# The first stage of a hybrid encoder block, with the order of TensorE's pieces in coarser groups

## What was changed

The order of TensorE's instructions inside the tile loop is changed, and nothing else: no instruction is added, removed or altered, and the order of all other engines is as before. Scores are issued for two heads at a time with two chunks of the 512-column bank between pairs; the eight chunks of the 256-column bank run in one piece; then the transposes of three heads of group a come together, and the 416-column bank goes in pairs of chunks, with the rest of the transposes, the attention products and the columns of x, q and k between them. Its last two chunks stand before the columns of k and the second attention product instead of after them.

```diff
--- before.py
+++ after.py
@@ -621,48 +621,30 @@
             for t in range(T):
                 a, b = 2 * (t - 2), 2 * (t - 2) + 1
                 product(t, 0, (0, 1))
-                scores(a, (0,))
-                product(t, 0, (2,))
-                scores(a, (1,))
+                scores(a, (0, 1))
                 rows_out(a - 1)
-                product(t, 0, (3,))
-                scores(a, (2,))
-                product(t, 0, (4,))
-                scores(a, (3,))
-                product(t, 0, (5,))
-                scores(b, (0,))
-                product(t, 0, (6,))
-                scores(b, (1,))
-                product(t, 0, (7,))
-                scores(b, (2,))
-                product(t, 1, (0, 1))
-                scores(b, (3,))
-                product(t, 1, (2, 3))
-                transposes(a, (0,))
-                product(t, 1, (4,))
-                transposes(a, (1,))
-                product(t, 1, (5,))
-                transposes(a, (2,))
-                product(t, 1, (6, 7))
+                product(t, 0, (2, 3))
+                scores(a, (2, 3))
+                product(t, 0, (4, 5))
+                scores(b, (0, 1))
+                product(t, 0, (6, 7))
+                scores(b, (2, 3))
+                product(t, 1, range(KC))
+                transposes(a, (0, 1, 2))
+                product(t, 2, (0, 1))
                 transposes(a, (3,))
-                product(t, 2, (0,))
                 x_columns(t + 1, 0)
-                product(t, 2, (1,))
-                transposes(b, (0,))
+                product(t, 2, (2, 3))
+                transposes(b, (0, 1))
                 attend(a)
-                product(t, 2, (2,))
-                transposes(b, (1,))
                 x_columns(t + 1, 1)
-                product(t, 2, (3,))
-                transposes(b, (2,))
+                product(t, 2, (4, 5))
+                transposes(b, (2, 3))
                 rows_out(a)
-                product(t, 2, (4,))
-                transposes(b, (3,))
                 q_columns(t)
-                product(t, 2, (5,))
+                product(t, 2, (6, 7))
                 k_columns(t)
                 attend(b)
-                product(t, 2, (6, 7))
             every = range(GA)
             scores(N - 4, (0, 1))
             rows_out(N - 5)
```

## The computation

```python
def window_gqa(q, k, v, sink, rel_bias):     # 8 query heads, 2 key heads, head size 64
    # each block of 128 queries attends to the 3 key blocks around it, |i-j| <= 128
    ...
    s = jnp.einsum('bnqhgd,bnkhd->bnhgqk', qb, kb) * scale + bias
    m = jnp.maximum(jnp.max(s, axis=-1, keepdims=True), sink_l)
    e = jnp.exp(s - m)
    denom = jnp.sum(e, axis=-1, keepdims=True) + jnp.exp(sink_l - m)
    o = jnp.einsum('bnhgqk,bnkhd->bnqhgd', e / denom, vb)

def reference(x, ...):                       # x is 1024 x 1024
    h = rms_norm(x, norm_mix_g)
    z = h @ w_in                             # 1024 x 1184
    ya = window_gqa(z[q], z[k], z[v], sink, rel_bias)
    yb = mla(z[c_q], z[c_kv], z[k_rope], ...)
    ...                                      # output projection, routed experts, embedding gate
```

## The kernel as it stood

| | |
|---|---|
| median of three runs | 1212.18 us |
| the profiled execution: its time, its span | 1214.19 us, 1212.1 us |
| TensorE matmul, weight load | 1044.2 us (86%), 873.9 us (72%) |
| VectorE, ScalarE, GpSimd | 738.8 us (61%), 709.3 us (59%), 229.2 us (19%) |
| granted TensorE clock, mean | 0.93 |

### Its profile

How to read it: one execution, slowest core, us unless ns; L and a number is a source line. 1 busy time by engine, 2 the same in 40 slices (tenths; PEclk the granted TensorE clock), 3 DMA queues, 4 the chain that set the end, 5 groups by cost and what they waited for, 6 DMA issues and landing times. The chain is left out here.

```text
span 1212.1 us, 16410 instructions
## 1 busy us (share of the span) xinstructions
PE 1044.2 (86%) x5483; PEld 873.9 (72%) x5483; DVE 738.8 (61%) x1148; ACT 709.3 (59%) x1219; POOL 229.2 (19%) x592
## 2 busy tenths in 40 slices
PE   7999997668999999993999855599999999956996
PEld 5888886556878888873878743487787787734884
DVE  6454555346676776754443367268888888735554
ACT  7556555356776777754432244357777777636654
POOL 3633331040202111000000044113122222110000
PEclk9999999678999999996999759799999999987998
DMA  8210000010000000008332278369999999929343
GB/s 285 88 32 27 27 15 9 18 44 1 1 1 19 1 17 1 18 1 292 127 139 105 87 286 315 124 220 396 377 379 396 377 393 380 390 54 346 123 141 120
DMA packets 80254, 186.94 MB, mean 154 GB/s; under 512 B 7182, under 2 KB 17433, under 8 KB 80194
## 3 DMA queue, kind: packets, MB, share of 16 engines
q1 hardware_dynamic: 74128, 169.30, 37.6%
q0 software_dynamic: 4608, 16.78, 5.4%
q10 hardware_dynamic: 1458, 0.11, 0.1%
HBM read 156.79 MB, written 31.47 MB: 155 GB/s over the span
## 5 line engine op out<-in xcount | busy, mean ns | idle before, releaser
L2121 DVE TENSOR_TENSOR ex_w_lo<-ex_raw,ex_w_hi 128x2048 fp32r<-128x2048 f32 x90 | 202.4, 2289 | 53.6 <-ACT ex_w_hi L2069 53.6
L2069 ACT ACTIVATE ex_w_hi<-ex_raw 128x2048 fp32r<-128x2048 f32 x90 | 167.8, 1907 | 12.0 <-PE ex_gp L2006 8.7
L1308 ACT ACTIVATE la_pt_hi<-la_turned 128x512 fp32r<-128x512 f32 x128 | 70.9, 595 | 49.6 <-PE la_turned L1190 48.7
L1444 DVE TENSOR_TENSOR la_pt_lo<-la_turned,la_pt_hi 128x512 fp32r<-128x512 f32 x128 | 82.4, 685 | 27.8 <-ACT la_pt_hi L1308 27.3
L1436 DVE TENSOR_REDUCE la_mx<-la_score 128x1 f32<-128x1024 f32 x64 | 77.6, 1213 | 4.2 <-PE la_score L1181 4.2
L1300 ACT ACTIVATE la_probs<-la_score,la_nm 128x1024 f32<-128x1024 f32 x64 | 71.6, 1119 | 8.1 <-DVE la_nm L1438 8.0
L1190 PE MATMUL la_turned<-ident,la_probs 128*128 128x128 f32 x512 | 70.6, 277 | 5.3 <-DVE la_qk_lo L1431 3.2
L1190 PEld LDWEIGHTS la_turned<-ident,la_probs 128*128 128x128 f32 x512 | 59.3, 144 | 17.4 <-DVE la_qk_lo L1431 6.7
L559 PE MATMUL mx_prod<-mx_w_hi,mx_xT_hi 128*128 128x512 f32 (+2 forms) x192 | 71.3, 371 | 0.0
L561 PE MATMUL mx_prod<-mx_w_hi,mx_xT_lo 128*128 128x512 f32 (+2 forms) x192 | 66.3, 345 | 0.0
L560 PE MATMUL mx_prod<-mx_w_lo,mx_xT_hi 128*128 128x512 f32 (+2 forms) x192 | 66.2, 345 | 0.0
(11 more groups left out here) (321 smaller groups left out, 2926.3 us busy)
## 6 DMA issues: line engine op xcount, KB each, us to landing
ex_raw<-in_w_e_gate_dram SPq DMA_DIRECT2D x32, 1024.0 KB, 12.2
ex_raw<-in_w_e_up_dram SPq DMA_DIRECT2D x32, 1024.0 KB, 12.7
ex_raw<-in_w_e_down_dram SPq DMA_DIRECT2D x32, 1024.0 KB, 11.9
mx_rows<-in_x_dram SPq DMA_DIRECT2D x8, 512.0 KB, 3.6
oq_rows<-y SPq DMA_DIRECT2D x8, 512.0 KB, 5.9
oq_w_raw<-in_w_out_dram SPq DMA_DIRECT2D x16, 256.0 KB, 9.0
op_res<-in_x_dram SPq DMA_DIRECT2D x8, 512.0 KB, 4.3
x_acc<-op_xo SPq DMA_DIRECT2D x8, 512.0 KB, 2.8
```

The costliest lines, as they stand in the source:

```text
L1308: act.activation(pt_hi[:, g % 2, 4 * b:4 * b + 4, j * P:(j + 1) * P], bank(u, b, last)[:, :].rearrange("p (k q) -> p k q", k=4), ACT.Copy) ...
L1444: dve.tensor_tensor(here(pt_lo), bank(u, b, last)[:, :].rearrange("p (k q) -> p k q", k=4), view32(here(pt_hi)), ALU.subtract).then_inc(lo ...
L2069: act.activation(w_hi[:, u, :], raw[:, u, :], ACT.Copy).then_inc(hi_ready[u], 1)
L2121: dve.tensor_tensor(w_lo[:, u, :], raw[:, u, :], view32(w_hi[:, u, :]), ALU.subtract).then_inc(lo_ready[u], 1)
```

## Forecast, written ahead of the run

The prediction took TensorE to bound tiles 2 to 7; 3.6 us from changeovers plus about 5 us net from waits made 8.6 us, taken as 8, giving 1204.2 us, range 1199.5 to 1210.0 us.

## On the chip

New time over old: 0.9902, so faster.

The changed kernel took 1199.16 us (median of four runs, 1198.79 to 1203.84) beside 1213.37 us (1211.74 to 1216.32) for the kernel before: ratio 0.9902, interval 0.9881 to 0.9923, so 11.9 us less by the ratio (9.3 to 14.4). The profiled executions differ by 10.4 us of span.

A forecast was written before the change was run, and what follows sets the result against it.

The forecast's parts named there:

- TensorE sets the pace in tiles 2 to 7: First stage: a tile takes about 26 us, TensorE always has work apart from short waits, and a barrier ends the stage.
- Changing over between banks and transposes costs 0.15 us each time, and four fewer give 3.6 us: Tile loop: entering and leaves of transposes fall from ten to six a tile, saving 0.6 us each, 3.6 us in six.
- Most of 10.3 us of waits go: TensorE's waits for scaled rows (6.2 us), low parts (2.8) and ScalarE's copy (1.3) were expected mostly to go.
- About 4 us come back through a later first transpose: ScalarE gets the first transposed head 1.4 us later; buffer waits of 0.5 to 0.8 us a tile return, 4 us.
- The far worse case: Late first transpose makes the ScalarE, VectorE and buffer chain the limiter: TensorE waits 2.4 us more a tile, time 1218 us.
- Score pairs cost nothing: Score pairs in the tile loop cost nothing, since the two chunks between them outlast VectorE's two passes.

## Review

### Why the prediction had the direction and most of the size right, and its two terms wrong

**The main cause.** The change makes the kernel faster because TensorE, which sets the pace in the first stage, no longer comes to three pieces of attention before ScalarE and VectorE have their inputs ready. In each tile of the kernel before, TensorE stood still 0.70 us ahead of the first attention product (for VectorE's last low part), 0.54 us ahead of and in the return to rows (for ScalarE's copy) and 0.92 us ahead of the second attention product (for VectorE's scaled rows): 2.16 us in a tile of 26.75 us. The new order of the 416-column bank puts other matmuls there. With that part of the change alone a tile took 24.44 us and the kernel 12.5 us less (ratio 0.9897); with the other part alone (score pairs, 256-column bank in one run, three heads' transposes together) a tile took 27.56 us and the kernel 4.0 us more (ratio 1.0033, interval 1.0005 to 1.0060), as the fourth head's transposes came 0.83 us late for want of a buffer. Both together took 24.95 us a tile and 11.9 us less (0.9902). A single move, the last two chunks of the 416-column bank ahead of the columns of k and the second attention product, gave 0.80 us a tile from the kernel before (ratio 0.9950), and its undoing in the changed kernel cost 0.83.

**TensorE sets the pace in tiles 2 to 7, and the gain goes through to the end.** Right. The first stage ends 10.5 us earlier, and from there to the end the two traces take 973.2 and 973.4 us.

**Changing over between banks and transposes costs 0.15 us each time, and four fewer give 3.6 us.** Wrong: it costs next to nothing, and there are three fewer, not four (ten blocks of transposes in a tile before, seven after). The prediction read the first bank matmul after transposes (0.28 us until the next, where 0.19 is usual) as a loss. But the bank matmul follows the last transpose in 0.03 us, where transposes follow one another in 0.109: the 0.09 us is the last transpose's own time, shown one instruction later. Counted so, a run of three transposes in the kernel before costs 0.33 us and a run of nine in the changed one 0.99, both 0.11 for each transpose: in the changed kernel the bank matmul starts 0.90 us after the first of nine transposes, which is 8 x 0.109 + 0.03. The kernels confirm it. With only the 416-column part changed a tile has nine blocks of transposes and gains 2.31 us, 0.15 more than the three waits; with the whole change it has seven and gains 1.80 us, 0.17 more than the waits won and lost. The two further blocks are worth 0.02 us, where the prediction counts 0.30.

**Most of 10.3 us of waits go.** The place was right, the size was not. The 10.3 us were read from a stretch that reaches behind the loop: about 2.5 us of them, two waits for scaled rows, belong to the attention of the last two tiles, whose order is not changed. Of the 7.9 us in the loop 0.4 stayed. And what went is more than the list shows. The list of waits counts idle time from the modelled end of the matmul before: at the second attention product 0.68 us. What the order could win is the distance between starts: 1.06 us before and 0.14 us after, so 0.92. With the same difference at the two other places the three waits were 2.16 us in each of tiles 3 to 6, and some 12.6 us in all six tiles. The Trainium skill says in "Perfetto Trace Analysis", Tensor Engine Instruction, that the end of a TensorE instruction in a profile is estimated from its size and not observed. The trace agrees: the two transposes of k are shown with 0.38 us, and the next matmul starts 0.14 us after the first of them.

**About 4 us come back through a later first transpose.** Right in mechanism and nearly in size. ScalarE starts on the first transposed head 12.68 us after the tile's start instead of 11.89, VectorE ends the last low part at 16.78 instead of 15.97, and TensorE waits 0.32 us at the columns of x and 0.21 us at the second head of b: 0.53 us in each of tiles 3 to 6, which would be 3.2 us in six. The far worse case that the prediction allowed for, 2.4 us more of waiting in a tile, did not come.

**Score pairs cost nothing.** Right: four score matmuls in a row go out 0.17 us apart, as two did, and no wait for VectorE stands among them in tiles 3 to 7. The first transposes come 12.10 us after the tile's start instead of 10.66, which the 1.43 us of bank matmuls newly ahead of them account for.

**The columns of k, which the prediction did not count.** The new order of the 416-column bank also made TensorE wait for the low part of k twice: 0.60 us from start to start at the first scores of tile 2, one reason why that tile gained only 0.3 us, and 0.58 us at the first scores behind the loop. The kernel with only that part changed has both waits as well. In the changed kernel:

```profile
44.95 0.38 PE L578 MATMUL mx_score<-mx_ka_hi,mx_qa 128*128 128x256 f32 x1 [0.44 <-DVE mx_ka_lo L899]
...
189.56 0.44 PE L578 MATMUL mx_score<-mx_ka_hi,mx_qa 128*128 128x384 f32 x1 [0.42 <-DVE mx_ka_lo L899]
```

**The sum.** The prediction added 3.6 us for changeovers and 5 us net from waits, all in the loop. The tiles of the loop gained 0.3 + 4 x 1.80 + 1.5 = 9.0 us, near the predicted 8.6, but by luck: the changeovers gave next to nothing, and the waits gave nearly all of it, 2.16 - 0.53 = 1.63 us in each of tiles 3 to 6. Another 1.7 us came in the attention behind the loop, which was not counted. Predicted were 8 us, and 11.9 (9.3 to 14.4) measured, so the forecast of the gain came out low, with its direction right. The predicted 1204.2 us (range 1199.5 to 1210.0) stands against 1199.16 us measured, just below the range, or 1200.3, inside it, if the ratio is laid on the 1212.18 us from which the prediction started.

### What to carry to other kernels

On an engine with in-order work that sets the pace, compare distances from start to start, not the listed idle times and not single steps behind a change of kind: a step that looks long may be the work of the instruction before it. Then ask of each piece what it waits for and how much independent work stands between its producer's start and it; move independent work to there, and keep first links of long chains through other engines early. Coarse groups are no gain by themselves: here the coarse half of the change lost 0.8 us a tile, and the half that put the bank's chunks between dependent pieces won 2.3.

### What the runs showed that was not expected

- The attention of the last two tiles has the same instructions in the same order in all kernels, and took 40.5 us before and 38.8 us after, from its first scores to its last matmul. The granted clock differs: 0.76 and 0.78 of full speed over it (the level goes between 1.2 and 2.4 GHz), after tiles 2 to 7 at full clock. With only the 416-column part and with only the last two chunks moved it was 39.8 us at 0.80, with only the scores and the 256-column part 40.6 at 0.76, and with the move undone 38.6 at 0.82. Two lines each of the kernel before and the changed one, the last tile and what follows it; the columns are the stretch, its length, busy times of TensorE, its weight loads, VectorE, ScalarE and GpSimd, the clock, DMA share and GB/s:

```profile
172.08:198.32 26.24, 24.43 (x147) 21.84 (x147) 13.11 (x40) 14.16 (x40) 6.91 (x30) 1.00 0.03 11
198.32:238.85 40.53, 27.75 (x133) 22.43 (x132) 19.55 (x72) 18.52 (x61) 6.95 (x30) 0.76 0.04 14
```

```profile
164.80:189.56 24.76, 23.99 (x148) 21.60 (x146) 13.17 (x42) 14.52 (x41) 6.90 (x30) 1.00 0.04 12
189.56:228.40 38.84, 26.92 (x132) 21.73 (x132) 19.51 (x72) 18.61 (x62) 6.84 (x30) 0.78 0.04 14
```

  That the clock made this difference was not tested, and the clock alone does not put the kernels in order: 38.8 us at 0.78 is shorter than 39.8 at 0.80.
- Behind the first stage the six profiled executions took 968.6 to 973.4 us with the same instructions. A difference of single spans under 5 us says little here, while the time of tiles 3 to 6 repeated within 0.06 us from tile to tile of each trace.
- Matmuls of the banks start 0.119 us apart with 256 columns, 0.189 with 416 and 0.233 with 512, all at the full clock of 2.4 GHz. The Trainium skill gives in "TensorE: Matmul & The Clock Gate", Back-to-back issue gap, about 131 ns as the sustained spacing for 512 columns, and 216 ns by its formula for an isolated gap. The measured 233 ns is near the second and not the first.
